# First norm of a hybrid decoder layer: four early queries in place of two, and GpSimd's low parts behind the last norm

## The chip, the cores and the metric

The kernel runs on one core of a Trainium2 chip. The metric is the device time of one launch in microseconds. The engines are TensorE (PE; its weight loads are shown as PEld), VectorE (DVE), ScalarE (ACT), GpSimd (POOL) and SyncE (SP), which issues most of the DMAs.

## The reference

The reference is one inference step of a decoder layer: an mLSTM mixer and a sparse attention mixer over 512 prompt tokens and 8 x 4 sample tokens, merged by gates, a first layer norm, an expert mixer (PEER) and a second layer norm. What matters here is the passage from the first norm to the experts' keys:

```
h = layer_norm(DN_ALPHA * x + merged @ w_out, ln1_g, ln1_b)
q = (h @ peer_wq).reshape(tokens, 8 heads, 2, 128)
s = einsum('tpcd,pckd->tpck', q, peer_keys)      # then top 16 of each, top 16 of the pairs,
                                                 # gathered rows of peer_u and peer_v, gelu, sum
y = layer_norm(DN_ALPHA * h + peer_ffn(h), ln2_g, ln2_b)
```

There are 544 tokens, a model width of 1024, and 16 queries of 128 columns each (8 heads x 2 halves). The first 384 tokens go through the experts densely (all 16384 experts, weighted by a gate table), the last 160 tokens (128 of the prompt and the 32 samples) by gathered rows.

## The kernel before, in words

The program is a row of stages, one after the other: projection, mLSTM, compression, attention, merge, first norm, experts. Each stage is a block with one instruction stream for each engine, written out by hand and ordered by semaphores. At its end its semaphores are cleared and all engines meet at a barrier (line 78), so the next stage starts when the slowest engine is through.

**First norm** (`stage_norm1`). The tokens are treated in five tiles in the order 0, 3, 4, 1, 2 (`TILE`; tile 4 is the 32 samples, tiles 3 and 4 are the last 160 tokens). `products(k)` on TensorE multiplies the merged rows by w_out (lines 1974 to 1990). VectorE adds the residual (line 2072), takes the statistics and makes two large passes over the tile (`norm_rows`, lines 1883 and 1886), each of which reads two tensors of 128 x 1024 from SBUF: the second one signals `h_ready`. TensorE then transposes the tile into PSUM (`turn(k)`, line 2005), ScalarE copies it out (`high(k)`: to hTh as a rounded high part for the 384 dense tokens, to hT in full precision for the last 160), and VectorE forms the rest hTl = PSUM - hTh (`low(k)`, line 2048). GpSimd stores each tile of h to DRAM (line 1958).

The query weights come in tiles of two queries (1 MB) into a ring of three slots, `q_ring`. Slot 0 is loaded early in the stage; slots 1 and 2, with the keys between them, are issued by SyncE once the last product is finished (`o_psum` = 5). Each load has a semaphore of its own, `wq_in[slot]`. Of each query the dense tokens need a high and a low part of the weights: ScalarE rounds (`wq_hi`), GpSimd subtracts (`wq_lo`). For queries 0 and 1 this is done in the norm stage, GpSimd's part (line 1955) ahead of its store of the last tile.

`early_query(x)` (line 2013) computes query x of the last 160 tokens with unsplit 32-bit operands: 8 products, which the profile counts as 16 matmuls. Queries 0 and 1 are computed here, query 0 before `turn(4)` and query 1 behind it, in PSUM banks 2 and 3; ScalarE copies them into `q_T` (line 2107).

**Experts** (`stage_peer`). TensorE's loop over the 16 queries has two halves for each: the last 160 tokens (line 2583, left out for x < 2), and the dense ones from wq_hi with hTh and hTl and from wq_lo with hTh (lines 2589, 2590, 2594). ScalarE copies each half to its query slot `x % 4` (lines 2706 and 2708) and makes the high part of query x + 2 (line 2692), in order; GpSimd makes the low part from it (line 2488). `q_psum` and `q_done` count halves, so a query whose first half is left out counts 2 at once. Early in its loop ScalarE also waits for rows of h that are loaded back from DRAM (line 2697). After every fourth query TensorE multiplies with the keys (line 2517) and ScalarE copies the scores out (line 2725); VectorE ranks them (line 2139 and on), from which the indices of the gathered rows come. GpSimd fetches these rows by indirect DMA (line 2470), and VectorE multiplies them with h (line 2924) and sums them up (line 2932). The hidden products of the dense tokens follow on TensorE (lines 2528, 2529, 2534) with GpSimd making the low parts of their weights (line 2477), then the output products (line 2559).

Of the kernel before, what the change touches and what calls it, by code (L numbers as in the profile page):

```python
# [8 lines left out]
ALU = mybir.AluOpType  # L9
ACT = mybir.ActivationFunctionType  # L10
AX = mybir.AxisListType
F32 = mybir.dt.float32
# [4 lines left out]
P = 128  # L17
# [5 lines left out]
T = TP + TS  # L23
ND = 3
TD = ND * 128
TG = T - TD
NT = 5
# [1865 lines left out]
def stage_norm1(nc, s, io):  # L1893
# [17 lines left out]
    with ExitStack() as ctx:  # L1911
        x_in, gb_in, o_psum, o_read, chain, eps_done, sqrt_done = ([sem("n_x0"), sem("n_x1")], sem("n_gb"), sem("n_psum"),
                                                                  sem("n_read"), sem("n_chain"), sem("n_eps"), sem("n_sqrt"))
# [3 lines left out]
        qh_done = sem("n_wq_high")  # L1917
        ps = ctx.enter_context(nc.psum_tensor("ps_n", [P, 8, 512], F32))
# [30 lines left out]
        @block.gpsimd  # L1949
        def _(pool):  # L1950
            for k, t in enumerate(TILE):
                if k == NT - 1:
                    for x in range(2):
                        pool.wait_ge(qh_done, x + 1)
                        pool.tensor_tensor(s.wq_lo[:, x, :, :], s.q_ring[:, 0, :, x * P:(x + 1) * P],
                                           s.wq_hi[:, x, :, :].bitcast(F32), ALU.subtract)
                pool.wait_ge(h_ready, k + 1)
                pool.dma_start(io.h_rows[t * P:t * P + ROWS[t], :], hr[0:ROWS[t], k % 2, :]).then_inc(h_sent[k % 2], 16)

        @block.tensor  # L1960
        def _(pe):
            def products(k):
                t = TILE[k]
                ts = slice(t * P, t * P + ROWS[t])
                if k >= 2:
                    pe.wait_ge(o_read, k - 1)
                if k == 1:
                    pe.wait_ge(ml_done, 1)
                if k == SMP:
                    for dc in range(DC):  # L1970
                        for part, w in enumerate((s.wo_hi, s.wo_lo)):
                            for g in range(4):
                                cols = slice(256 * (g % 2), 256 * (g % 2) + 256)
                                last = pe.matmul(ps[32 * g:32 * g + 32, 2 * (k % 2), 0:256], s.mT[:, dc, ts],
                                                 w[g // 2][dc // 4][:, dc % 4, cols].bitcast(F32), start=(dc == 0 and part == 0),
                                                 stop=(dc == DC - 1 and part == 1))
                    last.then_inc(o_psum, 1)
                    return
                for q in range(2):
                    out = ps[:, 2 * (k % 2) + q, :]  # L1980
                    for dc in range(DC):
                        right = s.wo_hi[q][dc // 4][:, dc % 4, :]
                        if k == 0 and q == 1 and dc % 4 == 0:
                            pe.wait_ge(oh_done, dc // 4 + 1)
                        pe.matmul(out, s.mT_hi[dc][:, ts], right, start=(dc == 0), stop=False)
                        pe.matmul(out, s.mT_lo[:, dc, ts], right, start=False, stop=False)
                    for dc in range(DC):
                        if k == 0 and q == 1 and dc % 4 == 0:
                            pe.wait_ge(ol_done, dc // 4 + 1)
                        last = pe.matmul(out, s.mT_hi[dc][:, ts], s.wo_lo[q][dc // 4][:, dc % 4, :], start=False,  # L1990
                                         stop=(dc == DC - 1))
                last.then_inc(o_psum, 1)

            def turn(k):

                t = TILE[k]
                pe.wait_ge(h_ready, k + 1)
                for q in range(2):
                    n = 2 * k + q
                    if n >= 4:  # L2000
                        pe.wait_ge(t_hi, n - 3)
                        if TILE[k - 2] < ND:
                            pe.wait_ge(t_lo, 2 * N_DENSE[k - 2] + q + 1)
                    for c in range(4):
                        last = pe.transpose(ps[:, 4 + n % 4, c * P:c * P + ROWS[t]],
                                            hr[0:ROWS[t], k % 2, (4 * q + c) * P:(4 * q + c + 1) * P],
                                            s.ident[0:ROWS[t], 0:ROWS[t]])
                    last.then_inc(t_psum, 1)

            def early_query(x):  # L2010

                for dc in range(DC):
                    last = pe.matmul(ps[:, 2 + x, 0:T - TD], s.q_ring[:, 0, dc, x * P:(x + 1) * P], s.hT[:, dc, :],
                                     start=(dc == 0), stop=(dc == DC - 1))
                last.then_inc(q_psum, 1)

            products(0)
            products(1)
            turn(0)
            products(2)  # L2020
            products(3)
            turn(1)
            turn(2)
            products(4)
            turn(3)
            pe.wait_ge(s.wq_in[0], 16)
            pe.wait_ge(t_hi, 6)
            pe.wait_ge(o_read, NT - 1)
            early_query(0)
            turn(4)  # L2030
            early_query(1)

        @block.vector
        def _(dve):
# [51 lines left out]
        def _(act):  # L2086
# [17 lines left out]

            def query_out(x):
                act.wait_ge(q_psum, x + 1)
                act.copy(s.q_T[:, x, TD:T], ps[:, 2 + x, 0:T - TD])

            act.copy(s.mT_hi[DC - 1][:, last_m], s.mT[:, DC - 1, last_m]).then_inc(mh_done, 1)
            act.wait_ge(s.wo_in[1], 32)  # L2110
# [17 lines left out]
                act.copy(s.wq_hi[:, x, :, :], s.q_ring[:, 0, :, x * P:(x + 1) * P]).then_inc(qh_done, 1)  # L2128
            root(4)
            query_out(0)  # L2130
            high(4)
            query_out(1)
    sem.clear()


# [35 lines left out]
def stage_peer(nc, s, io):  # L2171
# [3 lines left out]
    ring, keysT = s.q_ring, s.keysT  # L2175
    hT, hTh, hTl = s.hT, s.hTh, s.hTl

    HC = 4
    NC = 16 + 7 * 8 + 8
    SG = 3  # L2180
# [10 lines left out]
    qt = s.q_T  # L2191
# [100 lines left out]
    with ExitStack() as ctx:  # L2292
# [212 lines left out]
        def _(pe):  # L2505
# [66 lines left out]
            for x in range(NQ):  # L2572
                if x % 2 == 0:
                    pe.wait_ge(w_in[(x // 2) % 3], 16 * (x // 6 + 1))
                for half in range(2):
                    u = 2 * x + half
                    if u >= 4:
                        pe.wait_ge(q_done, u - 3)
                    if x < 2 and half == 0:
                        continue  # L2580
                    if half == 0:
                        for dc in range(DC):
# [2 lines left out]
                    else:  # L2585
# [6 lines left out]
                            pe.wait_ge(ql_done, x - 1)  # L2592
                        for dc in range(DC):
                            last = pe.matmul(ps[:, u % 4, 0:TD], wq_lo[:, x % 2, dc, :], hTh[:, dc, :], start=False, stop=(dc == DC - 1))  # L2594
                    last.then_inc(q_psum, 2 if x < 2 else 1)
                if x % 4 == 3:
                    score(x // 4)
            for n in range(NCH):
# [30 lines left out]
        def _(act):  # L2629
# [64 lines left out]
            for u in range(2 * NQ):  # L2694
# [1 line left out]
                    act.wait_ge(h3_in, 16)  # L2696
                    act.copy(ps[:, 4:6, :], h3_raw[:, :].rearrange("p (a b) -> p a b", a=2)).then_inc(h3_ready, 1)
                x = u // 2
                if x < 2 and u % 2 == 0:
                    continue  # L2700
                act.wait_ge(q_psum, u + 1)
                if x >= 4:
# [2 lines left out]
                if u % 2 == 0:  # L2705
                    act.copy(qt[:, x % 4, TD:T], ps[:, u % 4, 0:T - TD]).then_inc(q_done, 1)
                else:
                    act.copy(qt[:, x % 4, 0:TD], ps[:, u % 4, 0:TD]).then_inc(q_done, 2 if x < 2 else 1)
                    if x + 2 < NQ:
                        query_high(x + 2)  # L2710
                    if x == NQ - 3:
                        high(0)
                        high(1)
# [571 lines left out]
```

## Time and profile before

| | us |
|---|---|
| median of three runs | 2167.01 |
| lowest and highest | 2165.47, 2167.32 |
| the profiled execution | 2169.9 |
| its span, first to last instruction | 2168.2 |
| TensorE busy in it | 2093.0 (97%) |
| VectorE busy | 1482.0 (68%) |
| ScalarE busy | 986.9 (46%) |
| GpSimd busy | 916.7 (42%) |

All times below are microseconds from the start of the span. A busy share is an average over stages with different limits; the mean granted TensorE clock is 0.988 of full speed. In a timeline an entry in square brackets is the time that the engine stood idle before the row, and what ended it.

### The profile page before, as it was taken

Reading aid. Unit: us, or ns where it says so; the run is one execution under the profiler, and the core shown is the slowest. Engines: PE = TensorE matmul, PEld = TensorE weight load, DVE = VectorE, ACT = ScalarE, POOL = GpSimd, SP = SyncE. Lnnn points to the kernel's source line nnn. Section 1 sums busy time; section 2 is a strip of 40 time slices with the busy share of each in tenths; the row PEclk is TensorE's granted clock in tenths of the full one; section 3 lists DMA queues with packets and bytes.
Section 4 is the critical chain, followed back from the end, with each engine's and each line's share of the span. In section 5 each row is a group of like instructions: output and inputs, shape, how many; then the busy total and the mean of one; then the engine's idle time right before and its main releaser. Section 6 shows DMA issues by size and latency. Waiting matters only on the chain.

```text
span 2168.2 us, 34384 instructions
## 1 busy us (share of the span) xinstructions
PE 2093.0 (97%) x13308; PEld 1861.3 (86%) x13308; DVE 1482.0 (68%) x3070; ACT 986.9 (46%) x1763; POOL 916.7 (42%) x615
## 2 busy tenths in 40 slices
PE   9999999978998998999999999999999999999998
PEld 8898988865655986999999999999998887888886
DVE  4334242456777455498889979876648899888886
ACT  2122322225777231333346666676544554445542
POOL 1000222331110001346877677777765555555530
PEclk9999999988999999999999999999999999999999
DMA  4354333456010533326889899999999999999992
GB/s 146 95 197 117 104 117 119 140 206 156 2 41 22 204 112 130 106 75 234 298 266 313 297 347 312 330 382 402 370 331 389 404 405 379 394 399 396 388 364 80
DMA packets 191242, 518.58 MB, mean 239 GB/s; under 512 B 15796, under 2 KB 85544, under 8 KB 186600
## 3 DMA queue, kind: packets, MB, share of 16 engines
q1 hardware_dynamic: 139656, 330.80, 43.4%
q0 software_dynamic: 50848, 184.53, 22.8%
q8 instruction: 106, 1.74, 0.3%
q10 hardware_dynamic: 576, 1.05, 0.1%
q14 instruction: 56, 0.46, 0.1%
HBM read 446.70 MB, written 73.75 MB: 240 GB/s over the span
## 4 chain that ended last, share of the span: by engine, by line
PE 56%; DVE 3%; ACT 0%; POOL 0%; issue 0%; DVEq 0%
PE ps_e L2559 24%; PE ps_e L2534 8%; PE ps_e L2529 7%; PE ps_e L2528 7%; PE ps_e L2551 3%; PE ps_e L2583 1%; PE ps_e L2589 1%; PE ps_e L2594 1%; PE ps_e L2590 1%; PE ps_e L2517 1%; DVE row L2924 1%; DVE one_b L2908 0%; DVE one_a L2908 0%; POOL u_lo L2477 0%; DVE oh L2842 0%
## 5 line engine op out<-in xcount | busy, mean ns | idle before, releaser
L2470 POOL DMA_INDIRECT row<-in_peer_v,sparse_idx x160 | 273.6, 1710 | 210.9 <-DVE y L2932 159.5
L2528 PE MATMUL ps_e<-hTh,u_hi 128*128 128x384 f32 x1024 | 347.1, 339 | 0.0
L2529 PE MATMUL ps_e<-hTl,u_hi 128*128 128x384 f32 x1024 | 346.7, 339 | 0.0
L2477 POOL TENSOR_TENSOR u_lo<-u_raw,u_hi 128x1024 fp32r<-128x1024 f32 x128 | 313.9, 2454 | 65.6 <-ACT u_hi L2634 56.9
L2559 PE MATMUL ps_e<-v_hi,w_hi 128*128 128x512 f32 x768 | 242.4, 397 | 0.0
L2559 PE MATMUL ps_e<-v_lo,w_hi 128*128 128x512 f32 x768 | 240.7, 394 | 0.0
L2559 PE MATMUL ps_e<-v_hi,w_lo 128*128 128x512 f32 x768 | 240.6, 394 | 0.0
L2952 DVE TENSOR_TENSOR v_lo<-v_raw,v_hi 128x1024 fp32r<-128x1024 f32 x128 | 158.1, 1237 | 85.0 <-ACT v_hi L2673 84.6
L2534 PE MATMUL ps_e<-hTh,u_lo 128*128 128x384 f32 x1024 | 207.7, 345 | 3.8 <-POOL u_lo L2477 3.8
L2673 ACT CAST v_hi<-v_raw 128x1024 fp32r<-128x1024 f32 x128 | 128.2, 1048 | 154.7 <-DMA v_raw<-in_peer_v 154.7
L2924 DVE CUSTOM_DVE_ANT_0 row<-row,ps_e 128x1024 f32<-128x1024 f32 x150 | 178.6, 1214 | 24.6 <-DMA row<-in_peer_u,sparse_idx 22.8
L2470 POOL DMA_INDIRECT row<-in_peer_u,sparse_idx x150 | 153.5, 1024 | 98.4 <-DVE sparse_hid L2924 75.7
L2528 PEld LDWEIGHTS ps_e<-hTh,u_hi 128*128 128x128 f32 x1024 | 193.0, 189 | 0.0
L2529 PEld LDWEIGHTS ps_e<-hTl,u_hi 128*128 128x128 f32 x1024 | 193.0, 189 | 0.0
L2534 PEld LDWEIGHTS ps_e<-hTh,u_lo 128*128 128x128 f32 x1024 | 176.4, 188 | 4.5 <-POOL u_lo L2477 4.5
L2559 PEld LDWEIGHTS ps_e<-v_hi,w_hi 128*128 128x128 f32 x768 | 145.1, 189 | 34.3 <-issue 0.8
L2559 PEld LDWEIGHTS ps_e<-v_lo,w_hi 128*128 128x128 f32 x768 | 144.6, 188 | 34.7
L2559 PEld LDWEIGHTS ps_e<-v_hi,w_lo 128*128 128x128 f32 x768 | 144.5, 188 | 33.8
L2932 DVE SCALAR_TENSOR_TENSOR y<-row,sparse_w,y 128x1024 f32<-128x1024 f32 x128 | 164.3, 1283 | 8.6 <-DMA row<-in_peer_v,sparse_idx 5.1
L250 PE MATMUL ps_proj<-xT_hi,w_hi 128*128 128x256 f32 (+2 forms) x528 | 151.8, 287 | 2.2 <-DVE xT_lo L332 1.7
L251 PE MATMUL ps_proj<-xT_lo,w_hi 128*128 128x256 f32 (+2 forms) x528 | 152.3, 289 | 0.0
L252 PE MATMUL ps_proj<-xT_hi,w_lo 128*128 128x256 f32 (+2 forms) x528 | 152.0, 288 | 0.0
(557 smaller groups left out, 4536.0 us busy)
## 6 DMA issues: line engine op xcount, KB each, us to landing
u_raw<-in_peer_uT SPq DMA_DIRECT2D x128, 512.0 KB
v_raw<-in_peer_v SPq DMA_DIRECT2D x30, 2048.0 KB, 10.4
hidden_gelu<-gelu_out SPq DMA_DIRECT2D x64, 384.0 KB
gate_tables<-g_buf SPq DMA_DIRECT2D x48, 512.0 KB
e_gate<-gate_tables SPq DMA_DIRECT2D x31, 768.0 KB
gelu_in<-hidden_gelu SPq DMA_DIRECT2D x31, 768.0 KB
w_raw<-in_w_tiles SPq DMA_DIRECT2D x45, 512.0 KB, 3.6
gw_raw<-in_merge_tiles SPq DMA_DIRECT2D x16, 512.0 KB, 3.9
```

The costliest lines, as they stand in the source:

```text
L250: pe.matmul(out, hi, s.xTh[:, dc, toks], start=(dc == 0), stop=False)
L251: pe.matmul(out, hi, s.xTl[:, dc, toks], start=False, stop=False)
L252: last = pe.matmul(out, lo, s.xTh[:, dc, toks], start=False, stop=(dc == DC - 1))
L2470: pool.indirect_dma_start(out=row[:, :], out_offset=None, in_=io.peer_u if i < U_END else io.peer_v, in_offset=bass.IndirectOffsetOnAxis(a ...
L2477: pool.tensor_tensor(u_lo[n % UB][:, :, :], u_raw[n % UB][:, :, :], u_hi[:, n % UH, :, :].bitcast(F32), ALU.subtract).then_inc(ul_done, 1)
L2528: pe.matmul(ps[:, n % 2, 0:TD], u_hi[:, n % UH, dc, :], hTh[:, dc, :], start=(dc == 0), stop=False)
L2529: pe.matmul(ps[:, n % 2, 0:TD], u_hi[:, n % UH, dc, :], hTl[:, dc, :], start=False, stop=False)
L2534: last = pe.matmul(ps[:, n % 2, 0:TD], u_lo[n % UB][:, dc, :], hTh[:, dc, :], start=False, stop=(dc == DC - 1))
L2559: last = pe.matmul(ps[:, 2 * t + half, :], w[u][:, c, ts], v[u][:, c, half * 512:(half + 1) * 512], start=(g == 0 and c == 0 and w is whi ...
L2924: dve.tensor_tensor_reduce(out=row, in0=row, in1=ps[:, 4:6, :], scale=1.0, scalar=0.0, op0=ALU.mult, op1=ALU.add, accum_out=hid[:, c:c + 1 ...
L2932: dve.scalar_tensor_tensor(out=acc, in0=row, scalar=wsp[:, c:c + 1], in1=acc, op0=ALU.mult, op1=ALU.add)\
L2952: dve.tensor_tensor(v_lo[g % 2][:, c, :], v_raw[g % 2][:, c, :], v_hi[g % 2][:, c, :].bitcast(F32), ALU.subtract).then_inc(vl_done, 1)
```

## The change

GpSimd makes the two low parts of the query weights behind its store of the last tile, not ahead of it. TensorE computes queries 0, 1 and 2 of the last 160 tokens ahead of the last turns, and query 3 behind them; before query 2 it waits for the second tile of query weights and for the last read of the products' PSUM banks, since queries 2 and 3 use banks 0 and 1. ScalarE copies four queries. In the expert stage the first halves of the first four queries (`SOON`) are left out in place of those of the first two.

```diff
@@ -1949,13 +1949,12 @@
         @block.gpsimd
         def _(pool):
             for k, t in enumerate(TILE):
-                if k == NT - 1:
-                    for x in range(2):
-                        pool.wait_ge(qh_done, x + 1)
-                        pool.tensor_tensor(s.wq_lo[:, x, :, :], s.q_ring[:, 0, :, x * P:(x + 1) * P],
-                                           s.wq_hi[:, x, :, :].bitcast(F32), ALU.subtract)
                 pool.wait_ge(h_ready, k + 1)
                 pool.dma_start(io.h_rows[t * P:t * P + ROWS[t], :], hr[0:ROWS[t], k % 2, :]).then_inc(h_sent[k % 2], 16)
+            for x in range(2):
+                pool.wait_ge(qh_done, x + 1)
+                pool.tensor_tensor(s.wq_lo[:, x, :, :], s.q_ring[:, 0, :, x * P:(x + 1) * P],
+                                   s.wq_hi[:, x, :, :].bitcast(F32), ALU.subtract)
 
         @block.tensor
         def _(pe):
@@ -2010,7 +2009,7 @@
             def early_query(x):
 
                 for dc in range(DC):
-                    last = pe.matmul(ps[:, 2 + x, 0:T - TD], s.q_ring[:, 0, dc, x * P:(x + 1) * P], s.hT[:, dc, :],
+                    last = pe.matmul(ps[:, (2 + x) % 4, 0:T - TD], s.q_ring[:, x // 2, dc, (x % 2) * P:(x % 2 + 1) * P], s.hT[:, dc, :],
                                      start=(dc == 0), stop=(dc == DC - 1))
                 last.then_inc(q_psum, 1)
 
@@ -2027,8 +2026,12 @@
             pe.wait_ge(t_hi, 6)
             pe.wait_ge(o_read, NT - 1)
             early_query(0)
+            early_query(1)
+            pe.wait_ge(s.wq_in[1], 16)
+            pe.wait_ge(o_read, NT)
+            early_query(2)
             turn(4)
-            early_query(1)
+            early_query(3)
 
         @block.vector
         def _(dve):
@@ -2104,7 +2107,7 @@
 
             def query_out(x):
                 act.wait_ge(q_psum, x + 1)
-                act.copy(s.q_T[:, x, TD:T], ps[:, 2 + x, 0:T - TD])
+                act.copy(s.q_T[:, x, TD:T], ps[:, (2 + x) % 4, 0:T - TD])
 
             act.copy(s.mT_hi[DC - 1][:, last_m], s.mT[:, DC - 1, last_m]).then_inc(mh_done, 1)
             act.wait_ge(s.wo_in[1], 32)
@@ -2128,8 +2131,10 @@
                 act.copy(s.wq_hi[:, x, :, :], s.q_ring[:, 0, :, x * P:(x + 1) * P]).then_inc(qh_done, 1)
             root(4)
             query_out(0)
+            query_out(1)
             high(4)
-            query_out(1)
+            query_out(2)
+            query_out(3)
     sem.clear()
 
 
@@ -2175,6 +2180,7 @@
     ring, keysT = s.q_ring, s.keysT
     hT, hTh, hTl = s.hT, s.hTh, s.hTl
 
+    SOON = 4
     HC = 4
     NC = 16 + 7 * 8 + 8
     SG = 3
@@ -2576,7 +2582,7 @@
                     u = 2 * x + half
                     if u >= 4:
                         pe.wait_ge(q_done, u - 3)
-                    if x < 2 and half == 0:
+                    if x < SOON and half == 0:
                         continue
                     if half == 0:
                         for dc in range(DC):
@@ -2592,7 +2598,7 @@
                             pe.wait_ge(ql_done, x - 1)
                         for dc in range(DC):
                             last = pe.matmul(ps[:, u % 4, 0:TD], wq_lo[:, x % 2, dc, :], hTh[:, dc, :], start=False, stop=(dc == DC - 1))
-                    last.then_inc(q_psum, 2 if x < 2 else 1)
+                    last.then_inc(q_psum, 2 if x < SOON else 1)
                 if x % 4 == 3:
                     score(x // 4)
             for n in range(NCH):
@@ -2696,7 +2702,7 @@
                     act.wait_ge(h3_in, 16)
                     act.copy(ps[:, 4:6, :], h3_raw[:, :].rearrange("p (a b) -> p a b", a=2)).then_inc(h3_ready, 1)
                 x = u // 2
-                if x < 2 and u % 2 == 0:
+                if x < SOON and u % 2 == 0:
                     continue
                 act.wait_ge(q_psum, u + 1)
                 if x >= 4:
@@ -2705,7 +2711,7 @@
                 if u % 2 == 0:
                     act.copy(qt[:, x % 4, TD:T], ps[:, u % 4, 0:T - TD]).then_inc(q_done, 1)
                 else:
-                    act.copy(qt[:, x % 4, 0:TD], ps[:, u % 4, 0:TD]).then_inc(q_done, 2 if x < 2 else 1)
+                    act.copy(qt[:, x % 4, 0:TD], ps[:, u % 4, 0:TD]).then_inc(q_done, 2 if x < SOON else 1)
                     if x + 2 < NQ:
                         query_high(x + 2)
                     if x == NQ - 3:
```

## Rows read from the trace of the kernel before

**Rows 1.** The page's section 4: the chain that ended last, shares of the span

```profile
PE 56%; DVE 3%; ACT 0%; POOL 0%; issue 0%; DVEq 0%
```

**Rows 2.** Timeline of PE, 849 to 865: start, length, engine, line, operation, count, idle before

```profile
849.22 1.03 PE L2005 MATMUL ps_n<-ident,hr 128*128 128x128 f32 x8
...
850.09 2.34 PE L2013 MATMUL ps_n<-hT,q_ring 128*128 128x160 f32 x16
...
858.72 1.97 PE L2005 MATMUL ps_n<-ident,hr 128*128 128x128 f32 x8 [6.29 <-DVE hr L1886]
...
860.48 2.85 PE L2013 MATMUL ps_n<-hT,q_ring 128*128 128x160 f32 x16
...
864.48 0.41 PE L2589 MATMUL ps_e<-hTh,wq_hi 128*128 128x384 f32 x1 [1.14 <-PEq L78]
```

**Rows 3.** Timeline of DVE, 849 to 864

```profile
849.48 1.28 DVE L2072 SCALAR_TENSOR_TENSOR hr<-xr,ps_n 128x512 f32<-128x512 f32 x2 [6.17 <-PE ps_n L1990]
...
852.58 2.81 DVE L1883 SCALAR_TENSOR_TENSOR hr<-hr,ln_mv,ln_gb 128x1024 f32<-128x1024 f32 x1
...
855.50 3.17 DVE L1886 SCALAR_TENSOR_TENSOR hr<-hr,ln_rs,ln_gb 128x1024 f32<-128x1024 f32 x1
...
861.35 0.69 DVE L2048 TENSOR_TENSOR hTl<-ps_n,hTh 128x512 fp32r<-128x512 f32 x1 [0.16 <-ACT hTh L2095]
```

**Rows 4.** Timeline of DVE, one norm earlier

```profile
840.64 1.28 DVE L1883 SCALAR_TENSOR_TENSOR hr<-hr,ln_mv,ln_gb 128x1024 f32<-128x1024 f32 x1
...
842.03 1.28 DVE L1886 SCALAR_TENSOR_TENSOR hr<-hr,ln_rs,ln_gb 128x1024 f32<-128x1024 f32 x1
```

**Rows 5.** Timeline of POOL, 843 to 876

```profile
851.96 5.62 POOL L1955 TENSOR_TENSOR wq_lo<-q_ring,wq_hi 128x1024 fp32r<-128x1024 f32 x2 [7.80 <-ACT wq_hi L2128]
...
858.96 0.57 POOL L1958 DMA_DIRECT2D h_rows<-hr  x1 [1.38 <-DVE hr L1886]
```

**Rows 6.** Chain of waits, 871 to 892: start, length, what

```profile
873.17 2.17 PE ps_e L2583 x16
...
879.55 2.17 PE ps_e L2583 x16
```

**Rows 7.** Timeline of ACT and POOL at the start of the expert stage

```profile
872.94 1.02 ACT L2697 COPY ps_e<-h_raw 128x1024 f32<-128x1024 f32 x1 [2.47 <-DMA h_raw<-h_rows]
...
874.26 1.05 ACT L2692 CAST wq_hi<-q_ring 128x1024 fp32r<-128x1024 f32 x1
...
875.39 2.40 POOL L2488 TENSOR_TENSOR wq_lo<-q_ring,wq_hi 128x1024 fp32r<-128x1024 f32 x1 [2.44 <-ACT wq_hi L2692]
```

**Rows 8.** Timeline of DVE and POOL, 1038 to 1046

```profile
1041.99 2.42 POOL L2477 TENSOR_TENSOR u_lo<-u_raw,u_hi 128x1024 fp32r<-128x1024 f32 x1
...
1043.93 1.22 DVE L2924 CUSTOM_DVE_ANT_0 row<-row,ps_e 128x1024 f32<-128x1024 f32 x1 [2.91 <-DMA row<-in_peer_u,sparse_idx]
```

**Rows 9.** Line 1932: second tile; landing of the third (issued 850.5); landing of the first

```profile
L1932 SPq DMA_DIRECT2D q_ring<-in_peer_wq x1: 379/379/379, 849.4 to 849.4; - x1
...
DMA to landing us min/median/max: 5.6/5.6/5.6
...
DMA to landing us min/median/max: 10.0/10.0/10.0
...
DMA to landing us min/median/max: 10.5/10.5/10.5
```

**Rows 10.** Windows: busy time of each engine, then granted clock, DMA share, GB/s

```profile
852.40:854.60 2.20, 0.03 (x1) 0.00 (x0) 2.17 (x3) 0.70 (x3) 2.20 (x2) 1.00 1.13 404
...
855.00:855.50 0.50, 0.00 (x0) 0.00 (x0) 0.46 (x3) 0.00 (x0) 0.50 (x1) 0.50 1.14 475
```

**Rows 11.** Timeline of ACT, 863 to 864

```profile
863.38 0.29 ACT L2107 COPY q_T<-ps_n 128x160 f32<-128x160 f32 x1 [2.06 <-PE ps_n L2013]
```

**Rows 12.** Waits, 845 to 990: in total, times, longest

```profile
DVE top L2139 <- ACT key_scores L2725: 32.7, 2, 23.3
```

**Rows 13.** Window of the last 548 us, line 2932 alone: DVE busy, clock, DMA share

```profile
1620.00:2168.00 548.00, 200.22 (x156) 0.99 0.91 359
```

## The prediction

> **What bounds the kernel now.** I read four views, in this order. The page first: the chain that ended last names TensorE alone with a large share [rows 1], so a microsecond counts where TensorE waits or where TensorE has work that could lie elsewhere. Then the timeline of TensorE at the end of the first norm [rows 2]: it ends early query 0 at 850.09 + 2.34 = 852.43, stands still until 858.72, does the eight transposes of the last turn in 1.97 us (the turn before took 1.03), then early query 1, and starts the next stage at 864.48. Third, the reason for the 6.29 us of standing still, in VectorE's timeline: the two large passes of the last norm take 2.81 and 3.17 us [rows 3], the same passes one norm earlier 1.28 each [rows 4]. GpSimd's two low parts run at that moment, 5.62 us from 851.96 [rows 5]. Last, the chain of waits at the start of the expert stage [rows 6]: the 160-token halves of queries 2 and 3 lie on it, 2.17 us each, with the next work of TensorE directly behind them.
>
> **Part 1: the low parts go behind the last norm.** On VectorE this removes 2.81 + 3.17 - 2 x 1.28 = 3.42 us. The norm's first pass starts at 852.58 as before, the second 1.39 us later (842.03 - 840.64) at 853.97, and h is ready at 855.25 in place of 858.67 [rows 3, 4]. GpSimd then issues the store of the rows, 0.29 us behind that as before, 855.54 to 856.11 [rows 5], and does the low parts, two of 2.40 us (the clean duration [rows 7]): 856.11 + 4.80 = 860.91. What is queued behind the store on GpSimd is only those two; nobody waits for them before the barrier of the stage, and the store now goes out 3.4 us earlier.
>
> Is VectorE clean beside them now? It has only the hTl subtractions left there, which read one operand from PSUM. The trace of before never shows these beside a GpSimd tensor operation. The nearest rows are VectorE's row product, also one input from PSUM and one from SBUF: it started at 1043.93 inside a GpSimd subtraction running from 1041.99, took 1.22 us, and the subtraction took 2.42 [rows 8]. So I take 0. The other end: all four subtractions (0.69 each in the group of one [rows 3], 2.8 together) push GpSimd to 863.7; nothing excludes a smaller price, none would be a gain. [...]
>
> **Part 2: four early queries.** TensorE runs queries 0 and 1 back to back. One costs 2.17 us in a busy stretch [rows 6] (the 2.34 of a group includes the drain of its last matmul), so query 1 ends at 854.6. Then a new wait: the second tile of query weights. Its load was issued at 849.4 and landed 5.6 us later, 855.0; the third, issued at 850.5, took 10.0 us [rows 9], so the first does not wait for the others' bytes. The wait for the last psum read is over at 850.76 (849.48 + 1.28 [rows 3]). Query 2 runs 855.0 to 857.2. Queued behind the weight wait is the last turn, and behind that ScalarE's casts and hTl: h is ready at 855.25, so the turn is now held 1.95 us by query 2. I take this in: turn 857.2 to 858.1 (1.03 less the overlap with the next group: 850.09 - 849.22 = 0.87), query 3 from 858.1 to 860.4.
>
> [...]
>
> ScalarE: before, the last copy of a query started 0.05 us behind its last matmul and took 0.29 [rows 2, 11]. Now query 3's ends at 860.4 + 0.05 + 0.29 = 860.75. The copies of queries 1 and 2 lie in its idle time; the turn's casts end near 859. VectorE's last hTl ends one subtraction later, near 860. The four engines so end at 860.4, 860.75, about 860 and 860.91: GpSimd is last by a hair. Before, the last was ScalarE at 863.38 + 0.29 = 863.67. **Gain of the stage: 863.67 - 860.91 = 2.76 us**, the barrier of 0.8 us (863.67 to 864.48) unchanged.
>
> **Part 3: the expert stage.** Two 160-token halves go: 2 x 2.17 = **4.34 us** [rows 6]. What is late next? In before's time, query 2's main half now starts at 873.17 and query 3's at 873.17 + (879.55 - 873.17 - 2.17) = 877.38. Query 3 needs its high part then; ScalarE made it from 874.26 to 875.31, although it had waited for the rows of h until 872.94. Its low part is wanted 16 matmuls of 0.176 us later, at 880.2; GpSimd ends it at 875.39 + 2.40 = 877.79 [rows 7]. Slack 2.1 and 2.4 us. Query 2's are a turn earlier on both engines, in front of 872.94 on ScalarE. So the whole 4.34 stays. The removed work stands ahead of the first key scores, and VectorE waits for scores twice, 32.7 us in all [rows 12]: its ranking, the gathers and the hidden products behind it start from the scores and move with them. I find nothing behind them that is tied to a time rather than to such a signal, so the shift is kept to the end.
>
> **Sum.** 2.76 + 4.34 = 7.1 us. The profiled execution took 2169.9 us (span 2168.2): it becomes 2162.8. The median of the three runs is 2167.01, 2.9 lower; the same 7.1 off it gives **2159.9 us**, 0.33% less. The three runs differ by 1.85 us, so 0.2% (4.3 us, from 2162.7 up) is about what can be told from no change.
>
> **Rivals.**
> (a) GpSimd becomes the bound: the hTl subtractions do hold it, or its store takes longer than 0.57 us. It ends at up to 863.7, the stage gains nothing, in all 4.3: 2162.7. Against it: VectorE and GpSimd side by side with nothing lost [rows 8]. Chance 8%.
> (b) The long passes of the norm are due to the loads, not to GpSimd: the loads also ran just then, DMA share 1.13 and 1.14 [rows 10]. Then h stays at 858.67, the store ends at 859.53, GpSimd at 864.3, the stage loses 0.7 and the whole gains 3.7: 2163.3. Against it: the same kind of pass, two large SBUF inputs, averages 200.22 / 156 = 1.28 us over the last 548 us at DMA share 0.91 [rows 13]. Chance 4%.
> (c) The weight wait, the one that ends on the other side. If the second tile lands late, the turn waits for weights that it does not need. [...] For it: the first tile's load, behind others, took 10.5 us, the third 10.0. Against it: the second took 5.6 in this very place, with the same loads behind it [rows 9]. Chance of a partial loss (landing at 858 to 860.5, 2163 to 2167) 4%, of slower 4%.
> (d) The gain of 7.1 is made and given back or added to behind the scores, where hundreds of gathers and low parts share GpSimd, VectorE and the DMA engines in an order that shifts a little: no row prices it; by the spread of the three runs I allow 2 us either way, and 5% for a loss of more than 3 us (2163 to 2165).
> (e) The change does not do what it says: TensorE still waits for the copies of queries 2 and 3 in the expert stage. They end ahead of the barrier; chance nil.
>
> **How the numbers follow.** Forecast, 75%: 2159.9, by itself 2158 to 2162. (a) 8, (b) 4, (c) 4 and 4, (d) 5. Faster by over 0.2% (below 2162.7) is the forecast and most of (a): 80%. Within 0.2%: the rest of (a), (b), the partial (c) and (d): 15%. Slower: the last of (c) and whatever I have not seen: 5%. The range 2157.3 to 2163.4 takes in the price bound of (a) and (b), and leaves out (c) and the tail of (d).
>
> **What would show it.** Right: both last norm passes at 1.28 us; h ready 3.4 us earlier; TensorE idle under 1 us between query 1 and query 2, at the upper clock; the last turn at 1.03 us; the next stage at 861.7; twelve 160-token halves in the expert stage where there were fourteen, and the first key scores 7.1 us earlier. Wrong: a norm pass still near 3 us (b), hTl subtractions or low parts longer than 0.69 and 2.4 (a), the second weight tile landing behind 856 (c), or scores 7.1 us earlier and the end not (d).

## The result and the profile after

The median of 15 runs is 2162.49 us (2159.89 to 2166.56), against 2168.39 us for the kernel before in 15 runs: a ratio of 0.9977, 95% interval 0.9970 to 0.9984. On 2167 us this is 5.0 us less (3.5 to 6.5), where I had forecast 7.1 less (0.9967): the interval does not reach the forecast gain. Taken off the 2167.01 that the forecast started from, the ratio gives 2162.0, where I had forecast 2159.9. A second set of 11 runs gave 0.9980 (0.9971 to 0.9990).

The profiled execution took 2159.89 us with a span of 2158.1, 10.1 less than the one before. Most of that is not the change: 6.47 us of it were there when the norm stage began (ScalarE's first row of the stage at 788.18, before 794.65), in stages whose code is the same:

```profile
794.65 0.39 ACT L2109 CAST mT_hi<-mT 128x240 fp32r<-128x240 f32 x1 [6.16 <-PEq L78]
...
788.18 0.39 ACT L2112 CAST mT_hi<-mT 128x240 fp32r<-128x240 f32 x1 [6.15 <-PEq L78]
```

Executions differ that much in the stages ahead, so I read the traces by stretches:

- P, from the first transpose of the turn behind the last product to TensorE's first matmul of the expert stage. Before 864.48 - 849.22 = 15.26 [rows 2].
- B, from there to the first key product. Before 886.51 - 864.48 = 22.03.
- C, from there to the end of the span. Before 1281.69.
- A, which the expectations use, is longer than P: it runs from ScalarE's first row of the norm stage to TensorE's first matmul of the expert stage. Before 864.48 - 794.65 = 69.83. Its part ahead of P is 54.5 to 54.6 us in every trace but one.

The first key product before, from which B and C are counted:

```profile
886.51 5.07 PE L2517 MATMUL ps_e<-keysT,q_T 128*128 128x128 f32 x40 [0.57 <-ACT q_T L2708]
```

TensorE after, as a timeline (start, length, engine, line, operation, idle before); these rows answer [rows 2]:

```profile
842.78 1.03 PE L2004 MATMUL ps_n<-ident,hr 128*128 128x128 f32 x8
...
843.65 4.51 PE L2012 MATMUL ps_n<-hT,q_ring 128*128 128x160 f32 x32
...
848.52 2.44 PE L2012 MATMUL ps_n<-hT,q_ring 128*128 128x160 f32 x16 [0.36 <-DMA q_ring<-in_peer_wq]
...
850.80 1.04 PE L2004 MATMUL ps_n<-ident,hr 128*128 128x128 f32 x8
...
851.67 2.34 PE L2012 MATMUL ps_n<-hT,q_ring 128*128 128x160 f32 x16
...
857.25 0.41 PE L2595 MATMUL ps_e<-hTh,wq_hi 128*128 128x384 f32 x1 [3.24 <-PEq L78]
```

P is 857.25 - 842.78 = 14.47. Everything that I forecast for TensorE up to its last query is there: queries 0 and 1 in one group, 0.36 us of idle time for the second weight tile, the last turn in 1.04 us at a granted clock of 1.00 (before, 1.97 us at 0.50, read from 858.70 to 860.50), query 3 out at 851.67 + 2.34 = 854.01, which is 11.2 us behind the first transpose (forecast 860.4 - 849.22 = 11.2). Then 3.24 us stand empty, before 1.14. VectorE, GpSimd and ScalarE in the same stretch, answering [rows 3, 5, 11]:

```profile
846.14 1.28 DVE L1883 SCALAR_TENSOR_TENSOR hr<-hr,ln_mv,ln_gb 128x1024 f32<-128x1024 f32 x1
...
847.52 1.28 DVE L1886 SCALAR_TENSOR_TENSOR hr<-hr,ln_rs,ln_gb 128x1024 f32<-128x1024 f32 x1
...
848.72 1.28 DVE L2051 TENSOR_TENSOR hTl<-ps_n,hTh 128x512 fp32r<-128x512 f32 x2
...
852.06 1.29 DVE L2051 TENSOR_TENSOR hTl<-ps_n,hTh 128x512 fp32r<-128x512 f32 x2 [2.05 <-ACT hTh L2098]
...
849.11 0.53 POOL L1953 DMA_DIRECT2D h_rows<-hr  x1 [11.38 <-DVE hr L1886]
...
849.65 4.68 POOL L1956 TENSOR_TENSOR wq_lo<-q_ring,wq_hi 128x1024 fp32r<-128x1024 f32 x2
...
854.05 0.29 ACT L2110 COPY q_T<-ps_n 128x160 f32<-128x160 f32 x1 [1.34 <-PE ps_n L2012]
```

The two norm passes take 1.28 us, the subtractions for hTl 1.28 for two, and GpSimd's pair 4.68 beside them. The last records of all engines end at 854.3, and the next stage begins at 857.25. Which transfers still ran can be read from the landings of the second weight tile and of GpSimd's last store, and in the windows behind them (busy time of PE, PEld, DVE, ACT, POOL, then granted clock, DMA share, GB/s; [rows 9, 10]):

```profile
DMA to landing us min/median/max: 5.5/5.5/5.5
...
DMA to landing us min/median/max: 7.1/7.1/7.1
...
854.00:855.00 1.00, 0.01 (x1) 0.00 (x0) 0.00 (x0) 0.29 (x1) 0.34 (x1) 1.00 0.34 135
...
855.00:856.20 1.20, 0.00 (x0) 0.00 (x0) 0.00 (x0) 0.00 (x0) 0.00 (x0) 1.00 0.05 20
...
856.20:857.20 1.00, 0.00 (x0) 0.00 (x0) 0.00 (x0) 0.00 (x0) 0.00 (x0) 1.00 0.00 0
...
858.50:861.50 3.00, 3.00 (x11) 3.00 (x10) 0.00 (x0) 0.00 (x0) 0.00 (x0) 0.50 0.97 358
```

The landing of the same store before, issued at 858.96:

```profile
DMA to landing us min/median/max: 3.0/3.0/3.0
```

The store of h, issued at 849.11, lands 7.1 us later, at 856.2 (before: 3.0 us behind 858.96). It is not slowed evenly: of the 144 packets of GpSimd's DMA queue in this stretch 5 move before 853.0, 89 in the microsecond behind it and 46 in the next, while the queue of the loads moves 0.32 to 0.37 MB in each microsecond up to 853.0 and 0.04 MB in the one behind. The last of the store is a trickle, a DMA share of 0.05, with every engine idle; the expert stage starts 1.05 us behind its landing. The third weight tile, issued at 844.0, landed 12.5 us later, at 856.5, so this trace alone does not tell which of the two the stage waited for. And TensorE's clock falls in the expert stage: 0.50, the lower level, from 858.5 to 861.5, where before it was 1.00, the upper one, throughout (864.5 to 886.0). The first key product, and VectorE's waits for the scores [rows 12]:

```profile
876.50 5.07 PE ps_e L2523 x40
...
DVE top L2144 <- ACT key_scores L2731: 29.9, 2, 20.5
```

B is 876.50 - 857.25 = 19.25, 2.78 less than before, where two 160-token halves are 4.34. ScalarE copies 12 such halves in the expert stage where there were 14, so the work is gone; the 1.5 us that are missing from 4.34 are those of the lower clock (B is 17.77 in after_again, the same kernel at a granted clock of 1.00 from 862.5 to 880.0). VectorE's waits for scores fall from 32.7 to 29.9 us. C is 2158.1 - 876.50 = 1281.60, before 1281.69: the shift that reaches the scores is kept to the end. The stretches add up to 0.79 + 2.78 + 0.09 = 3.7 us in this pair of traces.

### The profile page after: what moved, and what is told of

Same layout as the page of the kernel before. It is cut to its first block, busy times and chain, and to the rows that moved or that the text cites. A ratio compares the mean times of both kernels' runs of the same rounds, so it can differ in the third digit from the quotient of the medians.

```text
span 2158.1 us, 34387 instructions
## 1 busy us (share of the span) xinstructions
PE 2089.6 (97%) x13308; PEld 1858.0 (86%) x13308; DVE 1475.0 (68%) x3070; ACT 987.0 (46%) x1763; POOL 918.2 (43%) x615
## 3 DMA queue, kind: packets, MB, share of 16 engines
q10 hardware_dynamic: 576, 1.05, 0.1%
## 4 chain that ended last, share of the span: by engine, by line
PE 56%; DVE 3%; ACT 0%; POOL 0%; issue 0%; DVEq 0%; ACTq 0%
PE ps_e L2565 24%; PE ps_e L2540 8%; PE ps_e L2535 8%; PE ps_e L2534 8%; PE ps_e L2557 3%; PE ps_e L2589 1%; PE ps_e L2595 1%; PE ps_e L2596 1%; PE ps_e L2600 1%; PE ps_e L2523 1%; DVE row L2930 1%; DVE one_b L2914 0%; DVE one_a L2914 0%; POOL u_lo L2483 0%; DVE oh L2848 0%
## 6 DMA issues: line engine op xcount, KB each, us to landing
gate_tables<-g_buf SPq DMA_DIRECT2D x48, 512.0 KB, 10.1
```

## Experiments

Two theories stood for the missing microseconds. S: at the end of a block GpSimd waits until its own DMAs have landed, so the last store of h ends the norm stage; put among the loads it lands late. R: GpSimd's subtractions really end 2 us behind their records. Two smaller rivals come with them: Q, the stage waits for the loads of SyncE that are still under way, and D, the wait for GpSimd's DMAs costs 2 us even where they have landed. The sums by stretches (gain is against before's P + B = 37.29):

| kernel | store issued, landed | last record ends | P | B | gain P + B | C |
|---|---|---|---|---|---|---|
| before | 858.96, 861.96 | 863.67 | 15.26 | 22.03 | | 1281.69 |
| changed | 849.11, 856.2 | 854.34 | 14.47 | 19.25 | 3.57 | 1281.60 |
| after_again | 854.49, 861.5 | 859.79 | 14.36 | 17.77 | 5.16 | 1281.81 |
| after_third | 855.64, 862.7 | 860.87 | 14.45 | 19.29 | 3.55 | 1281.65 |
| e1_no_drain | 853.14, 860.5 | 858.73 | 12.78 | 17.76 | 6.75 | 1281.44 |
| e2b_sp_store | 852.41, 859.9 | 858.04 | 12.50 | 17.76 | 7.03 | 1281.78 |
| e2c, the same | 851.2, 858.7 | 856.72 | 12.37 | 17.76 | 7.16 | 1282.80 |
| e3_store_alone | 851.02, 854.8 | 856.26 | 12.84 | 17.76 | 6.69 | 1281.60 |
| e4_low_only | 854.28, 860.7 | 859.49 | 13.79 | 22.03 | 1.47 | 1282.82 |
| e5_queries_only | 858.25, 862.4 | 861.60 | 14.91 | 19.29 | 3.09 | 1281.63 |
| e6_store_last | 858.55, 861.6 | 859.46 | 14.75 | 17.76 | 4.78 | 1281.77 |
| e7_queries_sp_store | 856.5, 860.6 | 860.16 | 13.95 | 17.77 | 5.57 | 1281.55 |
| e8_low_sp_store | 852.7, 859.0 | 857.63 | 12.00 | 22.01 | 3.28 | 1281.55 |

Each landing is the issue plus the trace's time from issue to landing. after_third, e6, e7 and e8 are single executions, read by their traces alone; the others have a time as well, but each row of the table is one trace.

**after_again: the changed kernel once more.** No edit.

> The changed kernel once more. Measures: A, from ScalarE's first work in the norm stage to TensorE's first work in the expert stage (before 864.48 - 794.65 = 69.83 us, changed 857.25 - 788.18 = 69.07); B, from there to the first key product (before 22.03, changed 19.25); C, from there to the end of the span (1281.69 and 1281.60). Theory S (the norm's block ends when GpSimd's last store has landed, since GpSimd drains its own DMAs at the end of a block): the store again lands about 7 us behind its issue, A 69 to 69.3. B is 17.7 where the clock stays at the upper level and 19.3 where it falls. C 1281.6. Rival R (GpSimd's two subtractions last 2 us longer than their records): A 69.1 whatever the store's landing. Time 5 us below before, as first measured (0.9977).

A 68.93, just under the 69 to 69.3 that both theories gave; P 14.36, the store again 7.0 us under way, the expert stage 1.0 behind its landing. B is 17.77 here: the granted clock stayed at 1.00 (862.5 to 880.0) although TensorE stood 3.06 us. Time 0.9980 (0.9971 to 0.9990).

**e1_no_drain: the norm's block without GpSimd's drain.**

```diff
-        block = ctx.enter_context(nc.Block())
+        block = ctx.enter_context(nc.Block(no_gpsimd_drain=True))
```

What the edit takes away can be read in the packed traces, in records that the timeline leaves out. In the changed kernel's, GpSimd has a DRAIN for the end of this block (L1911) that ends at 856.45, 0.25 us behind the landing of its store and 2.1 us behind its last subtraction; the expert stage begins 0.80 us behind it. In after_again and after_third it ends 0.2 and 0.3 us behind the landing. In e1's trace GpSimd has none at L1911.

> Changed kernel, GpSimd's drain at the end of the norm's block left out (the store is waited for where its buffer is used again). Theory S: the barrier comes behind ScalarE's last copy and GpSimd's second subtraction, some 66.2 us from the stage's start, A = 67.1; TensorE stands only 1.2 us, the clock stays up, B = 17.7; together 3.5 us less than the changed kernel's trace, and 7.1 less than before. Rival R (the subtractions really last longer than recorded) and rival Q (the loads of SyncE that are still under way hold the end of the block): A 69.1 as in the changed kernel, B 19.3. C 1281.6 in both.

ScalarE's last copy, the landing of the store, and TensorE's first row of the expert stage:

```profile
858.44 0.29 ACT L2110 COPY q_T<-ps_n 128x160 f32<-128x160 f32 x1 [1.34 <-PE ps_n L2012]
...
DMA to landing us min/median/max: 7.4/7.4/7.4
...
859.60 0.41 PE L2595 MATMUL ps_e<-hTh,wq_hi 128*128 128x384 f32 x1 [1.20 <-PEq L78]
```

The store lands at 853.14 + 7.4 = 860.5, 7.4 us behind its issue (7.1 and 7.0 with the drain), and the expert stage starts 0.9 us ahead of that, at 859.60, 0.87 behind ScalarE. R is out: the subtractions are untouched (4.69 us for the pair), and the stage starts 1.22 us behind their last record. Q is out too: the third weight tile, issued at 848.1, landed 12.7 us later, at 860.8, and held nothing. A 67.31, forecast 67.1. Time 0.9964 (0.9951 to 0.9977). S holds, and with it the gain is 6.75 where I had forecast 7.1.

**e2b_sp_store and e2c_sp_store_again: the last store issued by SyncE.**

```diff
             load_queries(2)
+            k, t = NT - 1, TILE[NT - 1]
+            sp.wait_ge(h_ready, NT)
+            sp.dma_start(io.h_rows[t * P:t * P + ROWS[t], :], hr[0:ROWS[t], k % 2, :]).then_inc(s.h_last, 16)
...
                 pool.wait_ge(h_ready, k + 1)
-                pool.dma_start(io.h_rows[t * P:t * P + ROWS[t], :], hr[0:ROWS[t], k % 2, :]).then_inc(h_sent[k % 2], 16)
+                if k < NT - 1:
+                    pool.dma_start(io.h_rows[t * P:t * P + ROWS[t], :], hr[0:ROWS[t], k % 2, :]).then_inc(h_sent[k % 2], 16)
```

with the waits for h_sent[0] at 48 turned into h_sent[0] at 32 and h_last at 16.

> Changed kernel, the last store of h issued by SyncE in place of GpSimd, with a semaphore of its own; it stands behind the same loads. Theory S: GpSimd has nothing under way at the end of the block, A = 67.0 (GpSimd starts its subtractions 0.5 us earlier, so ScalarE's copy is last), B = 17.7, 3.5 us less than the changed kernel. Rival R: A 68.6 to 69.1. Rival Q: A 69.1, since SyncE then has one transfer more under way. C 1281.6.

> The changed kernel with SyncE issuing the last store once more, for a second trace and a tighter time. A 67.1, B 17.8, C 1281.7, 7.0 us less than before by the trace: a ratio of 0.9968 against before (the first measurement gave 0.9958, from 0.9943 to 0.9973).

GpSimd's subtractions, ScalarE's last copy, the landing, and TensorE's start in e2b:

```profile
852.48 4.70 POOL L1960 TENSOR_TENSOR wq_lo<-q_ring,wq_hi 128x1024 fp32r<-128x1024 f32 x2 [11.18 <-DVE hr L1886]
...
857.75 0.29 ACT L2114 COPY q_T<-ps_n 128x160 f32<-128x160 f32 x1 [1.34 <-PE ps_n L2016]
...
DMA to landing us min/median/max: 7.5/7.5/7.5
...
858.86 0.42 PE L2600 MATMUL ps_e<-hTh,wq_hi 128*128 128x384 f32 x1 [1.15 <-PEq L78]
```

The same 512 KB, in SyncE's queue in place of GpSimd's, landing 7.5 us behind their issue, 1.1 us behind the start of the next stage. P falls by 15.26 - 12.50 = 2.76, and B by 4.27. That the first is the forecast term of the stage to the digit is chance: e2c gives 2.89, and the forecast had GpSimd issue the store. Times 0.9958 (0.9943 to 0.9973) and 0.9965 (0.9952 to 0.9979): both intervals hold the forecast 0.9967. This version beats the kernel before. It is also ahead of the changed kernel: in the same set of runs the five of e2b took 2157.82 to 2161.20 us, and ten of the eleven of after_again took longer than the slowest of these. The intervals against the kernel before overlap a little with the changed kernel's, so the size of this lead is better read from the traces (P + B 30.26 and 30.13, against 32.13 to 33.74).

**e3_store_alone: the loads held back until the store has landed.**

```diff
             load_queries(1)
+            sp.wait_ge(h_sent[0], 48)
             sp.dma_start(s.keysT[:, :, :], io.peer_keysT).then_inc(s.keys_in, 16)
             load_queries(2)
```

> Changed kernel, but SyncE issues the keys and the third tile of query weights only when the last store of h has landed, so the store has the DMA engines almost for itself (the second tile is still loaded ahead of it). Theory S: the store lands in about 3 us (3.0 before the change), ahead of ScalarE's and GpSimd's end, A = 67.1, B = 17.7. Rival R: A stays 69.1. Rival D (draining GpSimd's DMAs costs 2 us whether they have landed or not): A 69.1. If keys or third tile land late for their first use, B grows; they have 10 us and more, so I expect none.

```profile
DMA to landing us min/median/max: 3.8/3.8/3.8
...
855.81 0.29 ACT L2111 COPY q_T<-ps_n 128x160 f32<-128x160 f32 x1 [1.34 <-PE ps_n L2013]
...
857.54 0.41 PE L2596 MATMUL ps_e<-hTh,wq_hi 128*128 128x384 f32 x1 [1.77 <-PEq L78]
```

The second weight tile had landed at 850.2 and the DMA engines stood idle from 850.2 to 851.0, so the store went out alone. It lands in 3.8 us (854.8), ahead of ScalarE's end, and P is 12.84, with the drain in place: the stage starts 1.28 us behind GpSimd's last record, in e1 without the drain 1.22. So the drain costs at most 0.1 us by itself once the DMA has landed (rival D out), and it is the loads that make the store late (3.8 us without them beside it, 7.0 to 7.4 among them in the changed kernel and e1). Why it took 3.8 us and not the 3.0 of before and of e6, where GpSimd had no subtraction behind it, no run here tells. The keys and the third tile, issued 10 us later than in the changed kernel, cost nothing: B 17.76. Time 0.9968 (0.9955 to 0.9982).

**e4_low_only: part 1 alone**, the kernel before with the low parts behind the stores.

> The kernel before with part 1 alone: low parts behind the store of the last tile, still two early queries. Theory S (the block ends when GpSimd's last store has landed): h is ready 3.4 us earlier than before, the store goes out 3.4 us earlier, into the middle of the loads, and lands 7 us later, about 863.6 - 1.0 in before's time: A 68.9 to 69.2 in place of 69.83, B 22.0 as before; gain 0.6 to 0.9 us, within 0.2%. Without S (the end of the compute engines decides) query 1 would be out near 860, A 66.4, a gain of 3.4 us.

```profile
854.04 1.97 PE L2004 MATMUL ps_n<-ident,hr 128*128 128x128 f32 x8 [2.87 <-DVE hr L1886]
...
858.71 0.29 ACT L2106 COPY q_T<-ps_n 128x160 f32<-128x160 f32 x1 [2.08 <-PE ps_n L2012]
...
DMA to landing us min/median/max: 6.4/6.4/6.4
...
861.75 0.41 PE L2588 MATMUL ps_e<-hTh,wq_hi 128*128 128x384 f32 x1 [3.08 <-PEq L78]
```

A was 68.33, below my 68.9 to 69.2, since the store landed in 6.4 us and not in 7: 860.7, and the stage starts 1.07 behind. The turn runs at the lower clock (1.97 us, granted 0.50 from 854.0 to 856.0) as before. Of 3.42 us on VectorE the stage keeps 1.47, and C was 1.1 longer in this trace; time 0.9995 (0.9986 to 1.0004), nothing that can be told.

**e8_low_sp_store: part 1 alone, with SyncE's store** (edits of e4 and e2b together).

> Part 1 alone (two early queries), and the last store issued by SyncE. Theory S: ScalarE's last copy ends 65.6 us from the stage's start as in the run of the low parts alone, A 66.4 in place of 68.33; B 22.0. Without S: 68.3 as with GpSimd's store.

```profile
857.34 0.29 ACT L2110 COPY q_T<-ps_n 128x160 f32<-128x160 f32 x1 [2.03 <-PE ps_n L2016]
...
858.64 0.42 PE L2593 MATMUL ps_e<-hTh,wq_hi 128*128 128x384 f32 x1 [1.33 <-PEq L78]
```

A 66.57, forecast 66.4, and P 12.00: part 1 is worth 3.26 us by itself, and the store took 1.8 of them. (One execution; its time of 2164.02 says little.)

**e5_queries_only: part 2 alone**, the changed kernel with the low parts ahead of the last store.

> The changed kernel without part 1: four early queries, low parts ahead of the last store as before. The norm's two passes stay at 2.8 and 3.2 us and h is ready where it was (64.0 us from the stage's start), the store goes out behind it, late, and lands in 3 us. Theory S: store landed 67.3 us from the start of the stage, ScalarE's last copy at 67.6: A 68.4 to 68.6; the clock stays up, B 17.7; together 5.6 to 5.8 us less than before, so as much as the full change or more (its two traces: 3.5 and 5.2 less). If instead the low parts beside the norm cost what I had charged for them, the full change should be 2.7 us faster than this one.

```profile
851.82 2.84 DVE L1883 SCALAR_TENSOR_TENSOR hr<-hr,ln_mv,ln_gb 128x1024 f32<-128x1024 f32 x1
...
DMA to landing us min/median/max: 4.1/4.1/4.1
...
858.01 1.09 PE L2005 MATMUL ps_n<-ident,hr 128*128 128x128 f32 x8 [1.37 <-DVE hr L1886]
...
863.38 0.42 PE L2596 MATMUL ps_e<-hTh,wq_hi 128*128 128x384 f32 x1 [2.11 <-PEq L78]
```

A 69.47, a miss: I had the store landing in 3.0 us and it took 4.1, ending 862.4, and the stage starts 1.0 behind that. The norm pass is long again (2.84). TensorE's clock, which I had expected to stay up, fell in the expert stage after 2.11 us of idle time (0.50 from 865.0 to 867.0), B 19.29. Against the changed kernel with the same clock P is 14.91 to 14.45, and the gain of P + B is 3.09 where I had 5.6 to 5.8: with the store in the way, part 1 adds only 0.5 us to part 2. Time 0.9980 (0.9971 to 0.9989), the same as the full change's.

**e7_queries_sp_store: part 2 alone, with SyncE's store.**

> Four early queries without part 1 (low parts beside the last norm), and the last store issued by SyncE, so that it can't hold the block's end. Theory S: ScalarE's last copy ends 67.7 us from the stage's start as in the run of the queries alone, the expert stage follows 0.8 behind it: A 68.5, in place of 69.47 with GpSimd's store. Against the same with part 1 (67.08) this gives what moving the low parts is worth once the store is out of the way: 1.4 us, not the 3.4 that VectorE gains, since TensorE has query 2 to do in that time. B 17.8 or 19.3.

```profile
860.98 0.42 PE L2599 MATMUL ps_e<-hTh,wq_hi 128*128 128x384 f32 x1 [1.15 <-PEq L78]
```

A was 70.04 and not 68.5, because the products ahead took 1.5 us longer in this execution (the turn's first transpose 56.1 us into the stage, in all others 54.5 to 54.6). From there P is 13.95 (68.5 stands for 13.9), against 12.50 and 12.37 with part 1: part 1 is worth 1.5 us beside four early queries.

**e6_store_last: the store behind the subtractions.**

```diff
                 pool.wait_ge(h_ready, k + 1)
+                if k == NT - 1:
+                    for x in range(2):
+                        pool.wait_ge(qh_done, x + 1)
+                        pool.tensor_tensor(s.wq_lo[:, x, :, :], s.q_ring[:, 0, :, x * P:(x + 1) * P], ...
                 pool.dma_start(io.h_rows[t * P:t * P + ROWS[t], :], hr[0:ROWS[t], k % 2, :]).then_inc(h_sent[k % 2], 16)
-            for x in range(2):
...
```

> The changed kernel with GpSimd's last store behind its two subtractions, thus issued 4.7 us later, into nearly idle DMA engines. Theory S: landing 3 to 4 us behind an issue at 65.6 from the stage's start, the expert stage 1.0 behind it: A 69.6 to 70.6. Rival: if only the compute engines counted, A would be 67.6 (store issued 66.2, 1.3 for the barrier). B 17.8 or 19.3 by the clock.

```profile
853.93 4.68 POOL L1956 TENSOR_TENSOR wq_lo<-q_ring,wq_hi 128x1024 fp32r<-128x1024 f32 x2 [11.18 <-DVE hr L1886]
...
858.55 0.57 POOL L1958 DMA_DIRECT2D h_rows<-hr  x1
...
DMA to landing us min/median/max: 3.0/3.0/3.0
...
862.57 0.41 PE L2596 MATMUL ps_e<-hTh,wq_hi 128*128 128x384 f32 x1 [3.43 <-PEq L78]
```

Issued 4.4 us later than in the changed kernel, counted from the turn's first transpose (858.55 - 847.82 = 10.73, against 849.11 - 842.78 = 6.33), the store lands in 3.0 us in place of 7.1, at 861.6, and the stage starts 1.0 behind: A 69.29 by a hair under the range of S, P 14.75, 0.3 worse than the changed kernel. Over all runs with the loads in front, a store issued 6.0 to 10.7 us behind the first transpose lands 12.4 to 13.9 behind it, and only e3, where the loads wait, has it at 10.1. Within that range the moment of issue hardly matters. This fits the packets of the changed kernel's trace, where the store moves when the loads are nearly through.

**after_third: the changed kernel a third time.**

> A third look at the changed kernel for the clock. TensorE stood 3.24 us before the expert stage in the first trace, where the granted clock fell (B 19.25), and 3.06 in the second, where it did not (B 17.77). A 68.9 to 69.1, landing of the store 7.0 to 7.1. B is one of the two values.

P 14.45, the store 7.1 us, B 19.29, with a granted clock of 0.57 from 865.0 to 869.0. Over the three traces of the changed kernel the gain of P + B is 3.57, 5.16 and 3.55, on average 4.1; the timed 5.0 (3.5 to 6.5) and 4.3 hold this.

## Why the prediction was wrong, and where it was right

The step that failed is in part 1 and in the close of part 2: "nobody waits for them before the barrier of the stage, and the store now goes out 3.4 us earlier", and then four engines compared by their last instruction, with the barrier of 0.8 us taken as unchanged behind whichever is last. I looked at what is queued behind the store on GpSimd, and not at who waits for its landing. At the end of the block GpSimd does: its DRAIN there (L1911) ends 0.2 to 0.3 us behind the landing in the changed kernel, after_again, after_third, e4, e5 and e6, and e1, which has none, starts the next stage 0.9 us ahead of the landing. In every trace with its store and its drain in which the store landed last, the expert stage began 1.02 to 1.07 us behind the landing (changed, after_again, after_third, e4, e5, e6); with the drain off (e1), the store elsewhere (e2b) or the landing early (e3) it began 0.8 to 1.3 behind the last engine. (The landings are known to 0.1 us.) Before the change the landing (861.96) lay 1.7 us ahead of ScalarE's end, and I had cited that store's row for its issue only. Sending the store out earlier did not bring the landing forward: it went from 3.0 us to 7.1, because it was now issued while the keys and the third weight tile were loading (in e3, with these two held back, it took 3.8). Relative to the first transpose it even went back, from 861.96 - 849.22 = 12.7 to 13.4.

The number alone would have misled. A time of 2162.0 lies at the edge of what I gave the forecast by itself (2158 to 2162) and inside the range of 2157.3 to 2163.4, which was widened for rivals (a) and (b), at 2162.7 and 2163.3. Neither of them happened. That the time fell near theirs is luck, and by the number alone one of them would have been believed. A landing that ends a stage was not among the rivals at all.

A smaller error stands beside it. The barrier of 0.8 us, read behind ScalarE, is found again behind ScalarE (0.82 in e2b, e2c and e7). Behind GpSimd the next stage starts 1.2 to 1.3 us later (e1 1.22, e8 1.21, e3 1.28), and it was GpSimd that I had put last. So with the store out of the way but still issued by GpSimd the stage gives 2.48 (e1) and 2.42 (e3), not 2.76.

The second loss goes with the first. TensorE stands 2.1 us longer at the barrier, and in two of three traces its clock fell to the lower level in the expert stage (0.50 from 858.5 to 861.5 in the first): B 19.25 and 19.29 in place of 17.77, 1.5 us. Over all thirteen traces it fell in three of the six with 2.1 to 3.4 us of idle time there, and in none of the seven with 1.1 to 1.8. I had forecast the clock only for the gap between queries 1 and 2, where it stayed up: 1.00 from 848.5 to 854.0, with 0.36 us of idle time. That the turn takes 1.03 us and not 1.97 stands on this: before, TensorE had stood since 852.43, and the granted clock was 1.00 up to 854.6 and 0.50 from 855.0 [rows 10].

By its steps:

- Part 1, the passes of the norm at 1.28 us, h ready 3.4 us earlier: right (846.14, 847.52), so GpSimd's subtractions had been the cause. With them back beside the norm (e5) the passes take 2.84 and 3.19 again. Rival (b), the loads, is out: from 846.14 to 848.80 they ran at a DMA share of 1.09 beside the short passes.
- hTl beside the subtractions costs nothing: right, 1.28 and 1.29 us for two (before 1.27) and 4.68 for GpSimd's pair, where I had 4.80; rival (a) is out.
- The second weight tile in 5.6 us and an idle time of 0.4 us: right, 5.5 and 0.36 (0.2 to 0.7 in all runs with four early queries); rival (c) did not come about, and no run shows what its times of 2163 to 2167 stand for.
- The term of the stage, 2.76: 0.8 to 0.9 measured, and 2.4 to 2.9 in e1, e2b, e2c and e3, where the stage does not wait for a late store.
- The term of the expert stage, 4.34: 4.26 where the clock stayed (22.03 - 17.77), 2.78 and 2.74 where it fell. Queries 2 and 3 waited for neither of their parts.
- Kept to the end: right within 0.3 us in ten of twelve traces, 1.1 us lost in the other two (C 1282.80 and 1282.82). Rival (d) as a loss of over 3 us did not come about.

## What to carry to other kernels

Before moving work across a stage's end, list the transfers that the end waits for, with their landings, beside the engines' last instructions; here a landing that had been 1.7 us ahead of ScalarE's end was the next bound. Issued 6.3 us behind the first transpose in place of 9.7, into a burst of loads, this store landed at 13.4 in place of 12.7. Two ways around it worked here: to give the store to SyncE, whose transfer the stage's end did not wait for (e2b, the next stage 1.1 us ahead of the landing), and to hold back the loads that were not urgent (e3, 3.8 us to the landing). And compare traces by stretches around the change, since whole executions of this program differed by up to 6.5 us in stages that nobody had touched.

## What the runs showed that I had not expected

Whether TensorE's clock falls is not settled by how long it stood: it fell in the expert stage after 3.24, 3.30 and 2.11 us of idle time, and stayed up after 3.06, 3.08 and 3.43 us. In four of these, the changed kernel's three traces and e6, TensorE had run the same rows just ahead, and two fell (3.24, 3.30) and two did not (3.06, 3.43). The other two differ ahead: in e5 (2.11) it had stood 1.37 us before the last turn, in e4 (3.08) 2.87 us, and there the turn itself ran at the lower level. What decides between them no run here tells. The price was 1.5 us each time (B 19.25 and twice 19.29, in place of 17.77).
